# Attention 1 by groups of two heads: both score blocks, then both heads' turns, then the value products

## The edit

In layer 1 the steps go by groups of two (one query tile, both heads). In group p TensorE issues both score blocks, then the turns of both steps of group p - 1, then the value products: the prompt's in every fifth group, and three or two units at once in the other four. ScalarE does both exponentials of a group and then both copies of the turned blocks of the group before. VectorE does both maxima, then a copy of value sums where one is due in that group, then both normalizations. There are four probability buffers instead of two, two PSUM areas for turned blocks (one for each head of a group) and all value sums in bank 7. The last tile's queries are turned in two batches, after groups 2 and 6. Layer 0 keeps its order.

```diff
+CTX_AT = 4
+UNITS_AT = ((0, 5, 0, 3), (0, 6, 3, NB), (1, 7, 0, 3), (1, 8, 3, NB))
+LAST_GROUP = GROUPS + 4
...
+Q_TURN_AT = (2, NTILE + 1)
...
     def pbuf(l, s, n):
-        return Pb[l][:, (s % 2) * LKEYS:(s % 2) * LKEYS + n]
+        return G_P[s % 4][:, 0:n] if l else Pb[:, (s % 2) * LKEYS:(s % 2) * LKEYS + n]
+
+    def turned_at(s):
+
+        keys = step(s)[3]
+        return 4 * BANK if s % 2 == 0 else 6 * BANK if keys == P else 6 * BANK - P
...
# ScalarE
+        def heads_g(hook):
+
+            for p in range(GROUPS + 1):
+                for s in (2 * p, 2 * p + 1) if p < GROUPS else ():
+                    exp(1, s)
+                    hook(1, *divmod(s, PER_PAIR))
+                for j in (2 * p - 2, 2 * p - 1) if p else ():
+                    m, it, _, keys = step(j)
+                    act.wait_ge(S("p_turned"), STEPS + j + 1)
+                    if m:
                         act.wait_ge(S("pv_done"), wide_done(m - 1, HALF[(it - 1) // 2] if it else CTX))
+                    turned = ps[:, turned_at(j):turned_at(j) + keys]
+                    act.activation(pt_out_g(j), split(turned, NB) if it else turned, ACT.Copy).then_inc(S("pt_ready"), 1)
+                if p in Q_TURN_AT:
+                    batch = Q_TURN_AT.index(p)
+                    act.wait_ge(S("turned", 1), NKEYT + 1 + batch)
+                    for half in range(2):
+                        out, in_ = last_query(batch, half, 0)
+                        act.activation(out, in_, ACT.Copy, scale=SCALE[1]).then_inc(S("last_queries"), 1)
...
# VectorE
+        def heads_g(hook):
+
+            for p in range(LAST_GROUP):
+                if p < GROUPS:
+                    for s in (2 * p, 2 * p + 1):
+                        peak(1, s)
+                if p - 1 in Q_TURN_AT:
+                    batch = Q_TURN_AT.index(p - 1)
+                    dve.wait_ge(S("turned", 1), NKEYT + 1 + batch)
+                    for half in range(2):
+                        out, in_ = last_query(batch, half, 1)
+                        nc.vector.tensor_scalar(out, in_, SCALE[1], None, ALU.mult).then_inc(S("last_queries"), 1)
+                m, r = divmod(p - CTX_AT, NTILE)
+                if 0 <= m < PAIR and r == 0:
+                    prompt_out(1, m)
+                for half, at, _, end in UNITS_AT:
+                    m, r = divmod(p - at, NTILE)
+                    if 0 <= m < PAIR and r == 0 and end == NB:
+                        half_out(m, half)
+                if p < GROUPS:
+                    for s in (2 * p, 2 * p + 1):
+                        normalize(1, s)
+                        hook(1, *divmod(s, PER_PAIR))
...
# TensorE
+            for p in range(LAST_GROUP):
+                if p < GROUPS:
+                    for s in (2 * p, 2 * p + 1):
+                        if p:
+                            pe.wait_ge(S("exp_ready"), g + s - 1)
+                        score(s).then_inc(S("scored"), 1)
+                if 0 < p <= GROUPS:
+                    pe.wait_ge(S("pt_ready"), g + 2 * p - 2)
+                    if p - 1 == Q_TURN_AT[1]:
+                        pe.wait_ge(S("last_queries"), 8)
+                    turns(2 * p - 2)
+                m, r = divmod(p - CTX_AT, NTILE)
                 if 0 <= m < PAIR and r == 0:
                     context(m)
+                for half, at, first, end in UNITS_AT:
+                    m, r = divmod(p - at, NTILE)
+                    if 0 <= m < PAIR and r == 0:
+                        units(m, half, first, end)
+                if p in Q_TURN_AT:
+                    last_turns(Q_TURN_AT.index(p))
```

More of the change, by code:

```diff
@@ L67 @@
 QW = 2 * P
-HALF_AT, CTX_AT = (8, 13), 10
-HALF_OUT, CTX_OUT = (13, 18), 11
+GROUPS = PAIR * NTILE
+CTX_AT = 4
+UNITS_AT = ((0, 5, 0, 3), (0, 6, 3, NB), (1, 7, 0, 3), (1, 8, 3, NB))
+LAST_GROUP = GROUPS + 4
 ADA_G = 4
@@ L91 @@
 PROMPT_AT = 4
-Q_ROPE_AT, Q_TURN_AT, Q_OUT_AT = (0, 1, 2), 5, ((5, 6), (6, 7))
+Q_TURN_AT = (2, NTILE + 1)
 NQ, NK = HEADS * HD, KVH * HD
@@ L254, in qk_cols, with last_query @@
         return g_last[:, a * HD:b * HD] if t == LAT else g_qk[:, (t % 2) * (NQ + NK) + a * HD:(t % 2) * (NQ + NK) + b * HD]
-    def last_query(half, odd):
-        return (split(g_qT[half * HD:(half + 1) * HD], HEADS)[:, odd::2, LAT * P:NTILE * P],
-                split(ps[odd * HD:(odd + 1) * HD, 6 * BANK:8 * BANK], 8))
+    def last_query(batch, half, odd):
+        n = HEADS // 2
+        b = (7, 5)[batch]
+        return (split(g_qT[half * HD:(half + 1) * HD], HEADS)[:, batch * n + odd:(batch + 1) * n:2, LAT * P:NTILE * P],
+                split(ps[odd * HD:(odd + 1) * HD, b * BANK:(b + 1) * BANK], n // 2))
     def qk_work(t, i, a, b):
@@ L268, in program @@
     hT = [lambda t, o=o: ar(o + (2 + t % 2) * D, D) for o in (21120, 23040)]
-    Pb = (ar(17280, 2 * LKEYS), ar(17664, 2 * LKEYS))
+    Pb = ar(17280, 2 * LKEYS)
     PT = ar(18560, 4 * LKEYS)
@@ L273, in program @@
     W_PP = ring(12288 + 2 * NB * QW, 2 * P)
+    G_P = (ar(17664, LKEYS), ar(17664 + LKEYS, LKEYS), ring(15104, LKEYS), ring(15104 + LKEYS, LKEYS))
     oT = (ar(21120, PAIR * TOK), ar(21504, PAIR * TOK))
@@ L309, in pbuf, with pt_out_g @@
     def pbuf(l, s, n):
-        return Pb[l][:, (s % 2) * LKEYS:(s % 2) * LKEYS + n]
+        return G_P[s % 4][:, 0:n] if l else Pb[:, (s % 2) * LKEYS:(s % 2) * LKEYS + n]
+    def turned_at(s):
+        keys = step(s)[3]
+        return 4 * BANK if s % 2 == 0 else 6 * BANK if keys == P else 6 * BANK - P
     def ptbuf(s, n):
         return PT[:, (s % 4) * LKEYS:(s % 4) * LKEYS + n]
-    def pt_out(l, s):
+    def pt_out_g(s):
         m, it, h, keys = step(s)
-        if l == 0:
-            return ptbuf(s, keys)
         if it == 0:
@@ L346, in g_keys_of, with half_bank @@
         return ((0, j * P, half - j * P, 0), (1, 0, (j + 1) * P - half, half - j * P))
+    def half_bank(half):
+        return bank(7, QW, half * QW)
     def oT_out(it):
@@ L673, in scale, with exp, heads @@
             act.activation(a, a, ACT.Copy, scale=w_pair[:, t:t + 1]).then_inc(S("scaled"), 1)
-        def heads(l, hook):
-            g = l * STEPS
+        def exp(l, s):
+            keys, b = step(s)[3], s % HEADS
+            act.wait_ge(S("max_ready"), l * STEPS + s + 1)
+            act.activation(split(pbuf(l, s, keys), 2 if keys > P else 1), scores(s, keys), ACT.Exp, bias=hst[:, b:b + 1],
+                           accum_out=hsum[:, b:b + 1]).then_inc(S("exp_ready"), 1)
+        def heads(hook):
             for s in range(STEPS + 2):
@@ L681, in heads @@
                     keys = step(j)[3]
-                    act.wait_ge(S("p_turned"), g + j + 1)
-                    m, it = step(j)[0:2]
-                    if l == 0 and j >= 4:
+                    act.wait_ge(S("p_turned"), j + 1)
+                    if j >= 4:
                         act.wait_ge(S("pv_done"), (j - 4) // 2 + 1)
-                    if l and m:
-                        act.wait_ge(S("pv_done"), wide_done(m - 1, HALF[(it - 1) // 2] if it else CTX))
-                    turned = ps[:, 4 * BANK:4 * BANK + keys]
@@ L689, in heads @@
[L689 to L696, removed]
+                    act.activation(ptbuf(j, keys), ps[:, 4 * BANK:4 * BANK + keys], ACT.Copy).then_inc(S("pt_ready"), 1)
@@ new lines, in heads @@
+                if s < STEPS:
+                    exp(0, s)
+                    hook(0, *divmod(s, PER_PAIR))
+        def heads_g(hook):
[7 more added lines that the diff above has]
+                    if m:
+                        act.wait_ge(S("pv_done"), wide_done(m - 1, HALF[(it - 1) // 2] if it else CTX))
+                    turned = ps[:, turned_at(j):turned_at(j) + keys]
[6 more added lines that the diff above has]
+                        act.activation(out, in_, ACT.Copy, scale=SCALE[1]).then_inc(S("last_queries"), 1)
@@ L704, in hook @@
         def hook(l, m, r):
[L706 to L710, removed]
             if l == 0 and m + 1 < PAIR and r < 2:
@@ L891, in _ @@
         values_out(4)
-        heads(0, hook)
+        heads(hook)
         experts(0)
@@ L979, in _ @@
         act.wait_ge(S("turned_out", 1), NKEYT)
-        heads(1, hook)
+        heads_g(hook)
         experts(1)
@@ L1079, in prompt_out @@
             dve.wait_ge(S("pv_done"), wide_done(m, CTX) if l else m * NTILE + 1)
-            nc.vector.tensor_copy(oT_block(l, m, 0), oT_out(0)).then_inc(S("oT_prompt"), 1)
+            nc.vector.tensor_copy(oT_block(l, m, 0), bank(7, P)).then_inc(S("oT_prompt"), 1)
         def latent_out(m):
@@ L1089, in half_out, with peak @@
             dve.wait_ge(S("pv_done"), wide_done(m, HALF[half]))
-            nc.vector.tensor_copy(oT_block(1, m, 1 + 2 * half, 2), bank(6 + half, QW)).then_inc(S("oT_latent"), 1)
-        def heads(l, hook):
-            g = l * STEPS
+            nc.vector.tensor_copy(oT_block(1, m, 1 + 2 * half, 2), half_bank(half)).then_inc(S("oT_latent"), 1)
+        def peak(l, s):
+            b = s % HEADS
```

(125 more changed lines are left out.)

## The computation

```python
def block_attention(q, k, v, scale):
    def one_block(qblk):                      # 128 queries
        s = jnp.einsum('bqhgd,bkhd->bhgqk', qblk, k).astype(jnp.float32) * scale
        p = jax.nn.softmax(s, axis=-1).astype(v.dtype)
        return jnp.einsum('bhgqk,bkhe->bqhge', p, v)
...
            q_s = apply_rope(q_s, cos_gqa, sin_gqa)
            k_s = apply_rope(k_s, cos_gqa, sin_gqa)
            k_all = jnp.concatenate([cache_gqa[:, j, :, 0], k_s], axis=1)
            v_all = jnp.concatenate([cache_gqa[:, j, :, 1], v_s], axis=1)
            mix_s = gqa_attend(q_s, k_all, v_all, gqa_w_o[j])
```

## The kernel as it stood

| what | before |
|---|---|
| median of 3 runs | 1343.2 us (1342.35 to 1343.52) |
| span of the profiled execution | 1343.9 us |
| TensorE, VectorE, ScalarE busy in it | 93%, 44%, 31% |
| attention 1, first score to last value product | 828.5 to 1000.5 us |
| TensorE, VectorE, ScalarE busy in 914 to 932 us | 17.95, 12.82, 12.71 of 18 us |
| granted TensorE clock, 828 to 842, 842 to 860, 860 to 986, 986 to 998 us | 0.62, 0.82, 1.00, 0.72 |
| one step's scores in the chain of waits (L2041 x4) | 0.74 us |

### Its profile

How to read it: one execution, slowest core, us unless ns; L and a number is a source line. 1 busy time by engine, 2 the same in 40 slices (tenths; PEclk the granted TensorE clock), 3 DMA queues, 4 the chain that set the end, 5 groups by cost and what they waited for, 6 DMA issues and landing times.

```text
span 1343.9 us, 17051 instructions
## 1 busy us (share of the span) xinstructions
PE 1246.4 (93%) x5449; PEld 668.9 (50%) x5450; DVE 588.9 (44%) x1350; ACT 418.6 (31%) x845; POOL 56.0 (4%) x64
## 2 busy tenths in 40 slices
PE   5999899999989999998948998899999999999995
PEld 2554566666654474443424443455544484444441
DVE  1322455555543664222227445677743663232215
ACT  2332344444441121111123235667731121111123
POOL 0103000000000110000020000000000110000003
PEclk8999999999999999999979998899989999999997
DMA  9969999422362176999973003100040178999956
GB/s 375 402 274 412 410 411 412 189 95 96 102 225 104 47 263 196 357 354 354 385 298 132 8 1 154 42 1 1 1 127 33 63 263 261 359 291 313 355 228 243
DMA packets 92228, 290.07 MB, mean 216 GB/s; under 512 B 13337, under 2 KB 31452, under 8 KB 90748
## 3 DMA queue, kind: packets, MB, share of 16 engines
q1 hardware_dynamic: 43632, 180.77, 36.8%
q0 software_dynamic: 16640, 64.59, 12.2%
q10 hardware_dynamic: 31884, 43.78, 9.8%
HBM read 214.38 MB, written 74.73 MB: 215 GB/s over the span
## 4 chain that ended last, share of the span: by engine, by line
PE 80%; DMA 8%; DVE 4%; ACT 2%; SPq 2%; ACTq 2%; issue 1%; DVEq 1%; POOL 0%; POOLq 0%
PE ps L1960 16%; PE ps L1611 10%; PE ps L1628 9%; PE ps L1564 8%; PE ps L1989 7%; PE ps L1841 6%; PE ps L1804 4%; DMA arena<-in_moe_gu 4%; PE ps L2041 3%; PE ps L1906 3%; PE ps L1684 3%; PE ps L1659 3%; DMA arena<-in_ada_w 3%; PE ps L1579 2%; PE ps L1797 2%; PE ps L1814 2%
## 5 line engine op out<-in xcount | busy, mean ns | idle before, releaser
L1960 PE MATMUL ps<-arena 128*128 (+1 forms) x560 | 246.2, 592 | 0.0
L1564 PE MATMUL ps<-const,arena 128*128 128x128 f32 (+2 forms) x1000 | 157.6, 286 | 47.2 <-DVE arena L1047 17.2
L1564 PEld LDWEIGHTS ps<-const,arena 128*128 128x128 f32 (+2 forms) x1000 | 119.1, 145 | 126.1 <-issue 45.7
L1099 DVE TENSOR_REDUCE hst<-ps 128x1 f32<-128x640 f32 (+1 forms) x160 | 114.7, 717 | 119.5 <-PE ps L1841 82.3
L1611 PE MATMUL ps<-arena 128*128 128x512 f32 (+2 forms) x400 | 156.7, 548 | 8.1 <-DVE arena L1058 4.8
L1960 PEld LDWEIGHTS ps<-arena 128*128 128x128 f32 x560 | 103.8, 190 | 117.3 <-issue 117.2
L689 ACT ACTIVATE arena<-ps 128x640 f32<-128x640 f32 (+1 forms) x160 | 98.9, 618 | 178.6 <-PE ps L1564 155.7
L1628 PE MATMUL ps<-arena 128*128 128x512 f32 x320 | 142.0, 596 | 1.4 <-issue 1.4
L1989 PE MATMUL ps<-arena 128*128 (+1 forms) x280 | 126.1, 593 | 2.2 <-ACT arena L793 2.2
L694 ACT ACTIVATE arena<-ps,hst 128x640 f32<-128x640 f32 (+1 forms) x160 | 112.6, 704 | 20.9 <-DVE hst L1099 20.9
L1611 PEld LDWEIGHTS ps<-arena 128*128 128x128 f32 x400 | 76.5, 195 | 81.4 <-issue 63.7
(11 more groups left out here) (211 smaller groups left out, 1145.6 us busy)
## 6 DMA issues: line engine op xcount, KB each, us to landing
arena<-in_moe_gu SPq DMA_DIRECT2D x128, 512.0 KB, 12.5
arena<-in_ada_w SPq DMA_DIRECT2D x62, 768.0 KB, 11.7
slot_rows<-arena POOLq DMA_DIRECT2D x10, 4096.0 KB, 67.8
arena<-in_moe_w_down SPq DMA_DIRECT2D x64, 512.0 KB, 16.2
slot_rows<-arena ACTq DMA_DIRECT2D x33, 512.0 KB, 8.8
arena<-slot_rows ACTq DMA_DIRECT2D x124, 128.0 KB, 12.9
arena<-mod_rows ACTq DMA_DIRECT2D x12, 512.0 KB, 6.5
arena<-in_gqa_w_qkv SPq DMA_DIRECT2D x12, 512.0 KB, 15.6
```

Of the source, the lines that this page charges most:

```text
L1099: nc.vector.tensor_reduce(hst[:, b:b + 1], scores(s, step(s)[3]), AX.XY, ALU.max, negate=True)\
L1564: return nc.tensor.transpose(out, in_, ident[0:rows, 0:rows])
L1960: last = mm(bank(gu_bank(u)), e_xsT[:, nth(u, D)][:, k * P:(k + 1) * P], w(k * BANK, BANK), start=k == 0, stop=k == KD - 1)
```

## Expected

TensorE was taken to set the time in the second attention; waits on a longer VectorE and ScalarE chain give its saving back, a pair going from 19.0 to 19.5 us, 8 x 0.5 = 4 us slower: 1347 us, range 1334 to 1358.

## On the chip

The edit cost 0.9% of the run time.

| | before | changed |
|---|---|---|
| median of 8 runs each | 1343.4 us | 1356.9 us |
| lowest to highest | 1341.1 to 1351.1 us | 1350.3 to 1361.5 us |
| ratio to before, 95% interval | | 1.009 (1.0067 to 1.0114) |
| span of the profiled execution | 1343.9 us | 1350.2 us |
| TensorE, VectorE, ScalarE busy | 93%, 44%, 31% | 92%, 44%, 31% |

The changed kernel is slower, by 0.9% as the ratio has it and by 13.5 us between the medians. In the profiled runs the attention of layer 1 takes 9.8 us more. Ahead of it the profiled run of the changed kernel happened to be 3.5 us shorter (its first score starts at 824.99 us, that of before at 828.53), in code that the change doesn't touch; in four more kernels with the same code ahead the first score lies between 825.3 and 831.8. Behind it both need 342.9 us.

A forecast was written before the change was run, and what follows sets the result against it.

The forecast's parts named there:

- TensorE saves about 2.6 us a pair by grouping: Second attention, TensorE: turns, value units and scores grouped by two heads take a pair from 19.0 to about 16.4 us.
- Ten turns: TensorE, turns of both heads in a row: 0.26 + 9 x 0.11 = 1.25 us instead of 1.40.
- three value units: TensorE, value products issued together: 12 x 0.116 = 1.4 us instead of 1.74.
- two score blocks: TensorE, scores of both heads in a row: about 1.3 us instead of 1.48.
- The chain from the value products of the fourth group to the end of those of the prompt group: Copy out, normalizations, maximum, exponentials, copies, turns, value units: about 8.6 us for two groups with 6.1 us of TensorE work.
- Followed through all groups: Chain followed through all five groups: a pair of heads takes about 19.5 us, so 8 x 0.5 = 4 us slower.
- The second batch of the last tile's queries: Wait before the turns of group 7: about a microsecond at the start, which the smaller first batch may pay back.
- The strongest way to the other side: Chains overlap more than laid out: a pair takes 17.7 us, 8 x 1.3 gives 1333 us; chance of faster 0.29.

## Afterwards

### Why the prediction was right, and which steps missed

The measured outcome: the changed kernel takes 1356.9 us against 1343.4, a ratio of 1.009 (1.0067 to 1.0114). The forecast was 1347 us, slower, with a range up to 1358: the direction and the main mechanism (a chain over VectorE and ScalarE that makes TensorE wait) were right, the size was too small by 10 us: the clock stood in no term, and the queries were priced too low.

**Main cause.** A group is one query tile with both its heads; the prompt group is the one with the prompt's scores. With the value products last in the group, VectorE's copy of their sums waits for the end of the group, and behind it stand in a row two normalizations, a maximum, two exponentials and two copies of turned blocks before TensorE may turn again. TensorE therefore idles 1.50 us in each prompt group, and in most pairs its granted clock falls from 2.4 to 1.2 GHz right behind. The idle time alone eats nearly all that grouping gains (a pair of heads takes 18.83 us where the clock holds, 19.02 before); the fallen clock adds 1.6 us (20.42). Two runs show the cause. With only the value products put ahead of the turns the wait is gone, a pair takes 16.92 us and the kernel 1334.3. With only VectorE's copies of latent sums moved behind its normalizations a pair takes 17.76 us and the kernel 1341.7. That the fallen clock is a cost of its own is shown by a third, in which seven turns that produce nothing filled TensorE's idle time: the pairs from the third on take 18.83 us and the kernel 1347.7.

**TensorE saves about 2.6 us a pair by grouping (from 19.0 to 16.4): right, somewhat too high.** With the value products first, where nothing else holds TensorE up, the pair takes 16.92, so 2.1 us. Ten turns were put at 1.25 us and take 1.24 in the chain of waits; three value units at 1.4 and take 1.45; two score blocks at 1.3 and take 1.28, but 1.51 in one group of five, where the second waits for an exponential. (The 19.0 was worked out as 76.15 / 4, with one start from the timeline and one from the chain of waits; by the timeline alone it is 76.09 / 4 = 19.02.)

**The chain from the value products of the fourth group to the end of those of the prompt group takes 8.6 us: near at full clock.** It takes 8.3 us where the clock holds (871.8 to 880.1 us) and 9.9 where it falls (931.5 to 941.4). TensorE's work in it was put at 6.1 us and is 6.8 at full clock (8.3 less 1.50 of idle time), so the wait comes out at 1.5 us and not at 2.5.

**Followed through all groups a pair takes 19.5 us, 0.5 more than before: the step that failed.** It takes 18.83 us at full clock, 0.2 less than before, and 20.42 where the clock fell. The waits were put at 19.5 - 16.4 = 3.1 us a pair and cost 18.83 - 16.92 = 1.9; the clock had no term and costs 1.6. That 19.5 lies near the mean of 20.02 is therefore in part luck: two errors that partly cancel. The missing term is shown by the run that filled the idle time with seven useless turns: 18.83 us in every pair from the third to the seventh, kernel 1347.7 us, 9.2 us faster than the changed one (in its profiled run a quarter of the gain lies elsewhere, behind the wait for the queries, where the clock held this time). The trace of before held the warning. Ahead of these five turns TensorE idled 2.07 us, and they took 1.30 us instead of 0.77:
```profile
988.72 1.30 PE L1564 MATMUL ps<-const,arena 128*128 128x128 f32 x5 [2.07 <-ACT arena L689]
```

**The second batch of the last tile's queries costs about a microsecond: too small.** TensorE idled 3.0 us for it and ran at half the clock behind it, so that the second pair takes 27.5 us instead of 19.0. The first pair ends 5.4 us earlier than before, in part because its value products are shifted behind that point, and in part because the smaller first batch does pay back: TensorE waits 1.33 us for it, where it waited 3.40 for the whole one. Both pairs together take 3.1 us more. Turned right behind the first batch, the second made TensorE wait 3.1 us in the first pair instead; the kernel took 1353.0 us, about 4 less. The queries are therefore a smaller, second cause.

**The strongest way to the other side (a pair at 17.7 us gives 1333 us).** A pair of 17.76 us was measured, with VectorE's copies of latent sums moved, and the kernel took 1341.7. The gain of 1.3 us is there in the middle pairs only: TensorE still waited 2.96 us for the queries in the second pair, and from the seventh pair's prompt scores to the output projection the stage took 48.7 us against 49.2 before.

The Trainium skill, "TensorE: Matmul & The Clock Gate", section "HAM oscillation — how this bites in real kernels", describes a loop whose every round idles long enough to start the next one at half clock, and advises to order the loop so that TensorE stays busy. The trace agrees in kind, with less idle time, 1.50 us a round in three pieces: from the second pair on the clock falls in every prompt group but one, and from the third on in none once the idle time is filled. The Trainium skill's page "Perfetto Trace Analysis", section "Optimization Strategy", tells you to look for the semaphore behind each gap; here the gap of 0.70 us names ScalarE, and only the chain of waits leads on to VectorE's wait for TensorE's own last products.

What stays open: the profiled attention is 9.8 us longer, the medians differ by 13.5. The profiled run of the changed kernel, 1352.0 us, lies at the low end of its eight times (its third pair kept its clock, and the code ahead of the attention was 3.5 us shorter). The other runs have no trace, so the rest isn't attributed. Their mean granted clocks point to the clock: 0.970 in the shortest run (1350.3 us), 0.959 to 0.964 in the four longest (1358.1 to 1361.5 us). Where in the kernel it was lower isn't known. Nor is it shown why it held in the third pair and fell in the others.

### What to carry to other kernels

When an order is changed to save an engine's switching, follow one full round through the in-order queues of the other engines, and ask of each instruction that waits for the end of the group what stands behind it in its queue. Put such waits last in their own queue, or the work that they wait for early in TensorE's group: the first brought this kernel back to the time of before (1341.7 against 1343.4 us), the second made it faster (1334.3), with the same work. And price each new idle time of TensorE twice, for itself and for the half clock that may follow.

### What the runs showed of the hardware

- Three idle times of 0.51, 0.29 and 0.70 us, with two short products between them, were followed by half the granted clock in five pairs (ten turns in 2.39 us instead of 1.31). One of 0.70 us alone in the same place, in each of the pairs from the third on, was not: the clock stayed at 1.00. One of 0.51 us with the other two filled was not either.
- The same three idle times were not always followed by the fall: in the changed kernel's third pair (875.4 to 894.2 us) the clock held, in the next five it fell. Pairs of one run differ by that alone, 18.83 against 20.4 us. A wait of 3.02 us in the second pair was followed by half the clock in the changed kernel (ten turns in 2.37 us) and not in the one with the filled idle time (1.28 us).
- Useless work on the bottleneck engine made the kernel faster, 1347.7 us instead of 1356.9, as it filled time in which the engine had nothing else to do.
